# Down-projection of two token groups as seven block products

## What was changed

In the first 15 blocks the down tiles of token groups one and two (96 matmuls) become seven products of a two by two block scheme: the block's weights are split by hidden tile and by half of the outputs, the hidden values by hidden tile and token group. Each product is four tiles of three matmuls. GpSimd forms the four weight sums, DVE the four hidden-value sums; ACT and DVE split both. DVE adds four tiles of each product into `hT` or into the common term, which it adds into `hT` during the last block. Products run in pairs on the same PSUM banks, the second of a pair accumulating onto the first in some places. Group zero keeps its eight tiles. The remainder of the next up weights moves from DVE to GpSimd. Some semaphores elsewhere are merged, and the scratch area of dynamic DMAs is set to 512.

```diff
 # DVE
-                    hidden(b)
-                    if not is_last(b):
-                        add(b, range(0, KT))
-                        up_weights(b + 1)
-                        add(b, range(KT, 3 * KT))
+                    if is_last(b):
+                        for m in range(4):
+                            hidden(b, (m,))
+                            combine(m)
...
+                    s_lower(b, (S1, S3))
+                    hidden(b, (0, 1))
+                    s_lower(b, (S2,))
+                    hidden(b, (2, 3))
+                    s_lower(b, (S4,))
+                    t_first(b)
+                    hidden(b, (5,))
+                    t_others(b)
+                    for n in (T1, T3, T2, T4):
+                        add(b, range(2 * n, 2 * n + 2))
+                        t_lower(b, n)
+                    add_products(b)
...
+                def t_others(b):
+                    dve.tensor_tensor(b12, b22, b12, ALU.subtract).then_inc(t_ok.sem, 1)
+                    dve.wait_ge(t_ok.sem, t_ok.n(b, T1))
+                    dve.tensor_tensor(b22, b22, b11, ALU.subtract).then_inc(t_ok.sem, 1)
+                    dve.wait_ge(t_ok.sem, t_ok.n(b, T2))
+                    dve.tensor_tensor(b21, b21, b22, ALU.subtract).then_inc(t_ok.sem, 1)
+
+                def t_lower(b, n):
+                    hi, lo = t_parts(n)
+                    dve.wait_ge(st_hi_ok.sem, st_hi_ok.n(b, 4 + n))
+                    dve.tensor_tensor(lo, t_sum(n), hi.bitcast(F32), ALU.subtract).then_inc(st_lo_ok.sem, 1)
...
+                def add_product(b, first, banks, to):
+
+                    for m in range(4):
+                        dve.wait_ge(dn_full.sem, dn_full.n(b, first + m))
...
+                        src, dst = bank[banks[m]][:, 0:384], to(m)
...
+                            dve.tensor_tensor(dst, dst, src, ALU.add).then_inc(dn_add.sem, 1)
+
+                def add_products(b):
+                    add_product(b, F1, SET_A, lambda m: common[:, m])
+                    add_product(b, F2, SET_A, lambda m: hT[:, m, one])
+                    add_product(b, F5, SET_B, lambda m: hT[:, 4 + m, two])
+                    add_product(b, F7, SET_A, lambda m: hT[:, 4 + m, two])
+                    add_product(b, F3, SET_B, lambda m: hT[:, m, two])
+                    add_product(b, F4, SET_A, lambda m: hT[:, 4 + m, one])
+                    add_product(b, F6, SET_B, lambda m: common[:, m])
 # ACT
-                    hidden(b)
-                    if not is_last(b):
-                        up_weights(b + 1)
...
+                    s_upper(b, (S4,))
+                    hidden(b, (4, 5))
+                    t_upper(b)
+                    up_weights(b + 1)
 # GpSimd
+                def sums(b):
+
+                    for h in range(2):
+                        pool.wait_ge(dn_in[h].sem, dn_in[h].n(b, 15))
+                    if not is_first(b):
+                        pool.wait_ge(st_lo_ok.sem, st_lo_ok.n(b - 1, S4))
+                    pool.tensor_tensor(s32[:, 0], d_stage[:, 0, 512:1024], d_stage[:, 1, 512:1024], ALU.add).then_inc(s_ok.sem, 1)
+                    pool.tensor_tensor(s32[:, 1], d_stage[:, 0, 0:512], d_stage[:, 0, 512:1024], ALU.subtract).then_inc(s_ok.sem, 1)
...
+                def up_weights(b):
+                    for h in range(2):
+                        pool.wait_ge(uwh.sem, uwh.n(b, h))
+                        pool.tensor_tensor(uw_lo[:, h], w_stage[:, h], uw_hi[:, h].bitcast(F32), ALU.subtract).then_inc(uwl.sem, 1)
+
+                def body(b):
+                    sums(b)
+                    up_weights(b + 1)
 # TensorE
-                        down(b, range(3 * KT))
+                        down_first(b)
+                        down_products(b)
...
+                def down_products(b):
+
+                    b11_, b21_, b22_ = ((u_hi[:, h, g], u_lo[:, h, g]) for h, g in ((0, one), (1, one), (1, two)))
+                    pe.wait_ge(u_lo_ok.sem, u_lo_ok.n(b, 1))
+                    for m in range(4):
+                        pe.wait_ge(dn_add.sem, dn_add.n(b, 2 + m))
+                        product(b, plain(0, 0), b11_, SET_A, m, True)
+                    pe.wait_ge(u_lo_ok.sem, u_lo_ok.n(b, 3))
+                    for m in range(4):
+                        pe.wait_ge(dn_add.sem, dn_add.n(b, F1 + m))
+                        product(b, plain(1, 0), b21_, SET_A, m, False)
...
+                    for m in range(4):
+                        pe.wait_ge(dn_add.sem, dn_add.n(b, F2 + m))
+                        product(b, summed(S3), t_parts(T3), SET_A, m, True)
...
```

More of the change, by code:

```diff
@@ L162, in phase_project @@
         par_t, par_ok = sem("par_t"), sem("par_ok")
-        x_sq, x_ln, x_rstd, x_scaled = sem("x_sq"), sem("x_ln"), sem("x_rstd"), sem("x_scaled")
+        x_stat, x_scaled = sem("x_stat", 3), sem("x_scaled")
         x_turned, x_gained = sem("x_turned"), sem("x_gained", 2)
@@ L168, in phase_project @@
         acc_full, acc_read = sem("acc_full", 3), sem("acc_read", 3)
-        d_ok, d_fix, mixed = sem("d_ok"), sem("d_fix"), sem("mixed")
-        sq_ok, sum_ok, ln_ok, rs_ok, nrm_ok = (sem(n) for n in ("sq_ok", "sum_ok", "ln_ok", "rs_ok", "nrm_ok"))
+        mixed = sem("mixed", 3)
+        sq_ok, sum_ok, rs_ok, nrm_ok = sem("sq_ok"), sem("sum_ok"), sem("rs_ok", 2), sem("nrm_ok")
         low = sem("low_rank")
@@ L257, in _ @@
                 for t in range(NT):
-                    pool.wait_ge(x_rstd.sem, x_rstd.n(t))
+                    pool.wait_ge(x_stat.sem, x_stat.n(t, 2))
                     pool.tensor_scalar(x_scl[t % 2], x_tok[t % NX], stat[:, t:t + 1], 1.0, ALU.mult, ALU.mult).then_inc(x_scaled.sem, 1)
@@ L298, in head_rstd @@
                         act.wait_ge(sum_ok.sem, sum_ok.n(k))
-                        act.activation(nsq[:, g, 0:n], bank[6 + k % 2][:, 0:n], ACT.Ln, bias=eps[:, 0:1], scale=1.0 / HD).then_inc(ln_ok.sem, 1)
-                        act.wait_ge(ln_ok.sem, ln_ok.n(k))
+                        act.activation(nsq[:, g, 0:n], bank[6 + k % 2][:, 0:n], ACT.Ln, bias=eps[:, 0:1], scale=1.0 / HD).then_inc(rs_ok.sem, 1)
+                        act.wait_ge(rs_ok.sem, rs_ok.n(k, 0))
                         act.activation(nsq[:, g, 0:n], nsq[:, g, 0:n], ACT.Exp, scale=-0.5).then_inc(rs_ok.sem, 1)
@@ L314, in _ @@
                         act.wait_ge(x_turned.sem, x_turned.n(t - 2))
-                    act.activation(x_scl[b], x_tok[t % NX], ACT.Square, accum_out=stat[:, t:t + 1]).then_inc(x_sq.sem, 1)
-                    act.wait_ge(x_sq.sem, x_sq.n(t))
+                    act.activation(x_scl[b], x_tok[t % NX], ACT.Square, accum_out=stat[:, t:t + 1]).then_inc(x_stat.sem, 1)
+                    act.wait_ge(x_stat.sem, x_stat.n(t, 0))
                     act.activation(stat[:, t:t + 1], stat[:, t:t + 1], ACT.Ln, bias=eps[:, 0:1],
-                                   scale=1.0 / D_MODEL).then_inc(x_ln.sem, 1)
-                    act.wait_ge(x_ln.sem, x_ln.n(t))
-                    act.activation(stat[:, t:t + 1], stat[:, t:t + 1], ACT.Exp, scale=-0.5).then_inc(x_rstd.sem, 1)
+                                   scale=1.0 / D_MODEL).then_inc(x_stat.sem, 1)
+                    act.wait_ge(x_stat.sem, x_stat.n(t, 1))
+                    act.activation(stat[:, t:t + 1], stat[:, t:t + 1], ACT.Exp, scale=-0.5).then_inc(x_stat.sem, 1)
                     if t >= 2:
@@ L345, in _ @@
                 for n, (v, scale) in enumerate(((proj[0:64, 12, PAD:T], -2.0), (proj[:, 13, PAD:T], -1.0))):
-                    act.wait_ge(mixed.sem, mixed.n(n))
+                    act.wait_ge(mixed.sem, mixed.n(n, 2))
                     act.activation(v, v, ACT.Exp, scale=scale).then_inc(low.sem, 1)
@@ L438, in mix @@
                     dve.tensor_copy(last_p[:, 0, bass.ds(u, 1)], pu[:, S0 - 1:S0])
[L439 to L442, removed]
+                    dve.tensor_copy(last_p[:, 1, bass.ds(u, 1)], pu[:, T - 1:T]).then_inc(mixed.sem, 1)
+                    dve.wait_ge(mixed.sem, mixed.n(pos - 5, 0))
+                    dve.tensor_tensor(diff[:, S0:S0 + 1], par[:, bass.ds(u, 1)], pu[:, S0:S0 + 1], ALU.subtract).then_inc(mixed.sem, 1)
+                    dve.wait_ge(mixed.sem, mixed.n(pos - 5, 1))
                     dve.scalar_tensor_tensor(out=pu[:, PAD:T], in0=diff[:, PAD:T], scalar=par[:, bass.ds(u + ROWS["mu"][0], 1)],
                                              in1=pu[:, PAD:T], op0=ALU.mult, op1=ALU.add).then_inc(mixed.sem, 1)
-                    dve.wait_ge(mixed.sem, mixed.n(pos - 5))
+                    dve.wait_ge(mixed.sem, mixed.n(pos - 5, 2))
                 def head_norm(m):
                     for g, (c, n) in enumerate(GROUPS):
-                        dve.wait_ge(rs_ok.sem, rs_ok.n(3 * m + g))
+                        dve.wait_ge(rs_ok.sem, rs_ok.n(3 * m + g, 1))
                         dve.scalar_tensor_tensor(out=proj[:, 14 + m, c:c + n], in0=proj[:, 14 + m, c:c + n],
@@ L551, in head_sums @@
                         if k >= 2:
```

(213 more changed lines are left out.)

## The program it belongs to

```python
D_MODEL, D_FF = 1024, 4096
def block_output(x, o_r, o_a, attn_out_norm, w_out, norm2, w_up, w_down):
    o_a = rms_norm(o_a, attn_out_norm)
    h = x + jnp.concatenate([o_r, o_a], axis=-1) @ w_out
    u = rms_norm(h, norm2) @ w_up
    return h + jnp.square(jax.nn.relu(u)) @ w_down
```

## Baseline

| | before |
|---|---|
| time, median of 3 (lowest to highest) | 1499.59 us (1498.15 to 1502.11) |
| profiled execution: its time, its span | 1500.57 us, 1498.8 us |
| PE busy | 1453.0 us (97%) |
| DVE busy | 720.3 us (48%) |
| ACT busy | 555.3 us (37%) |
| POOL busy | 159.9 us (11%), none of it after the norm that precedes the MLP |
| mean granted TensorE clock | 0.988 |

### Profiler output for the unedited kernel

One profiled execution on the slowest core, in us unless ns is written; L12 is line 12 of the kernel. 1 busy time (PEld: TensorE's weight loads), 2 busy tenths in 40 slices (PEclk: granted clock), 3 DMA queues, 4 the chain that ended last, 5 costly groups with the idle time before them and its releaser, 6 DMA issues.

```text
span 1498.8 us, 37105 instructions
## 1 busy us (share of the span) xinstructions
PE 1453.0 (97%) x15784; PEld 1384.5 (92%) x15784; DVE 720.3 (48%) x1216; ACT 555.3 (37%) x1105; POOL 159.9 (11%) x172
## 2 busy tenths in 40 slices
PE   6999999899999999899899999999999999999998
PEld 5999999878888777799899999999999999999998
DVE  6114333567878774434554334543344443454335
ACT  7444211456665655523422232223322233222321
POOL 3000000223444331311000000000000000000000
PEclk9999999999999999999999999999999999999999
DMA  7121110000000002211211101101011011111003
GB/s 197 51 52 39 46 42 29 22 4 4 4 5 4 18 18 73 78 57 43 85 57 29 55 28 56 56 28 56 28 56 56 28 46 38 56 50 34 28 1 120
DMA packets 82201, 66.60 MB, mean 44 GB/s; under 512 B 14625, under 2 KB 74187, under 8 KB 82091
## 3 DMA queue, kind: packets, MB, share of 16 engines
q1 hardware_dynamic: 80187, 64.39, 14.6%
q10 hardware_dynamic: 1840, 0.53, 0.2%
q0 software_dynamic: 64, 0.03, 0.0%
HBM read 59.55 MB, written 5.44 MB: 43 GB/s over the span
## 4 chain that ended last, share of the span: by engine, by line
PE 51%; DVE 0%; ACT 0%; issue 0%
PE bank L118 17%; PE bank L116 17%; PE bank L117 17%; PE bank L2539 1%; DVE xn L2248 0%; ACT upper L2255 0%; DVE proj L2467 0%; DVE a_low L2261 0%; PE bank L2226 0%; ACT proj L2236 0%; DVE hT L2456 0%; ACT proj L2238 0%; DVE r_low L2261 0%
## 5 line engine op out<-in xcount | busy, mean ns | idle before, releaser
L116 PE MATMUL bank<-upper,w_first 128*128 128x384 f32 (+1 forms) x840 | 276.2, 329 | 4.3 <-DVE a_low L2261 2.9
L118 PE MATMUL bank<-upper,w_first 128*128 128x384 f32 (+1 forms) x840 | 274.7, 327 | 0.0
L2456 DVE TENSOR_TENSOR hT<-hT,bank 128x384 f32<-128x384 f32 (+1 forms) x384 | 198.6, 530 | 122.2 <-PE bank L118 119.6
L116 PE MATMUL bank<-u_hi,dw_hi 128*128 128x384 f32 (+1 forms) x768 | 250.7, 326 | 0.0
L118 PE MATMUL bank<-u_hi,dw_lo 128*128 128x384 f32 (+1 forms) x768 | 250.4, 326 | 0.0
L117 PE MATMUL bank<-u_lo,dw_hi 128*128 128x384 f32 (+1 forms) x768 | 250.2, 326 | 0.0
L2449 DVE TENSOR_TENSOR u_lo<-xn,u_hi 128x320 fp32r<-128x320 f32 (+1 forms) x96 | 51.6, 537 | 294.3 <-ACT u_hi L2411 294.3
L116 PEld LDWEIGHTS bank<-upper,w_first 128*128 128x128 f32 x840 | 158.3, 188 | 5.6 <-DVE a_low L2261 3.2
L118 PEld LDWEIGHTS bank<-upper,w_first 128*128 128x128 f32 x840 | 158.2, 188 | 0.0
L2393 ACT ACTIVATE dw_hi<-proj 128x1024 fp32r<-128x1024 f32 x32 | 32.2, 1054 | 303.7 <-PE bank L118 303.0
L116 PEld LDWEIGHTS bank<-u_hi,dw_hi 128*128 128x128 f32 x768 | 144.2, 188 | 0.0
(11 more groups left out here) (341 smaller groups left out, 2549.0 us busy)
## 6 DMA issues: line engine op xcount, KB each, us to landing
w_stage<-in_w_up SPq DMA_DIRECT2D x32, 512.0 KB, 4.7
proj<-in_w_down SPq DMA_DIRECT2D x32, 512.0 KB, 4.0
proj<-in_x SPq DMA_DIRECT2D x18, 512.0 KB, 5.2
w_stage<-in_w_in SPq DMA_DIRECT2D x16, 512.0 KB, 3.7
w_stage<-in_w_in SPq DMA_DIRECT2D x8, 256.0 KB, 4.2
out_y_prompt<-w_stage SPq DMA_DIRECT2D x4, 512.0 KB, 2.9
w_stage<-in_w_out SPq DMA_DIRECT2D x6, 256.0 KB, 3.1
w_stage<-in_w_out SPq DMA_DIRECT2D x12, 128.0 KB, 3.3
```

The source lines that it names most:

```text
L116: pe.matmul(out, hi, x_hi, start=first, stop=False)
L118: return pe.matmul(out, lo, x_hi, start=False, stop=last)
L2456: dve.tensor_tensor(hT[:, m, c:c + n], hT[:, m, c:c + n], bank[dn_bank(b, j)][:, 0:n], ALU.add).then_inc(dn_add.sem, 1)
```

## On the chip

The kernel now needs 3.7% more time.

The changed kernel takes 1555.8 us (median of 4 runs, 1553.03 to 1558.06), against 1499.32 us for the kernel before: a ratio of 1.0373, 95% interval 1.0351 to 1.0395, so 56.5 us more.

What follows compares the result with a forecast made beforehand. TensorE was taken to bound the down-projection before; after, its wait for VectorE's adds makes the down stage 2.7 us longer, 40 us in 15 blocks, taken as 34 for missed collisions: 1534 us, range 1486 to 1560.

Steps and rivals of the forecast that it cites:

- The saving: Down-projection: 96 matmuls of 384 columns become 84, saving 2.08 us a block, 31 us in all, if TensorE doesn't wait.
- The wait: Down stage: product two needs VectorE's four adds of product one; alone, this wait leaves a gain of 0.9 us a block.
- The collisions: Down stage: GpSimd's work falls on VectorE's four remainders; three lose 1 to 1.5 us each, product two starts near 14 us.
- The rule read from one held operation before the change: A VectorE operation with both inputs in SBUF is held until GpSimd's ends: 1.55 us for about 0.68 us.
- VectorE's chain alone: Down stage without GpSimd collisions: product two may start at about 10.3 us, while TensorE is free at 9.1 us.
- Some collisions will miss: Down stage: some GpSimd operations miss VectorE's remainders, so the loss of 40 us in 15 blocks is taken as 34.

## Review

### Why the prediction was right

The change made the kernel 56.5 us slower because GpSimd's operations hold VectorE's remainders in the down stage, TensorE waits for the adds that stand behind them, and its clock halves after the wait. With GpSimd's work put behind these remainders, and nothing else changed, the kernel took 1477.4 us instead of 1555.8 us, and was 1.5% faster than before the change.

- *The saving.* Twelve matmuls fewer a block at 0.173 us, 2.08 us a block or 31 us in all, were expected. With GpSimd put later, a block takes 45.9 us instead of 47.4 us (its weight split starts 45.92 us apart), so 1.5 us of the 2.08 us are there. The pause left before product two takes nearly all of the rest: its first matmul starts 0.61 us after the one before it, and the next 0.28 us later, where the pitch is 0.173 us each time: 0.54 us more in all.
- *The wait.* Product two was expected to wait for VectorE's adds of product one, which stand behind the remainders. The trace names these adds as what ended the wait, 3.1 us in a block. With the remainders made behind these adds that wait was gone and the kernel took 1476.6 us, though the collisions shrank there too.
- *The collisions.* Three of the four remainders were expected to lose 1 to 1.5 us each. They lost 1.9, 1.4 and 0.3 us, together 3.5 us: the sum was right, the single sizes were not. The start of product two agrees: 13.1 us after the up matmuls, against 9.6 us with GpSimd's work put later. The rule read from one held operation before the change was right: with both inputs in SBUF, VectorE stands until GpSimd's operation ends. The Trainium skill states that such an operation contends with a GpSimd operation that reads SBUF, under an exclusive lock ("SBUF — State Buffer", section "Who interferes with whom"), and that one with at most one SBUF input, outside the 2-port modes, does not. The trace agrees on both, with 2.44 us against 0.55 us for the remainders and 0.87 against 0.88 us for pairs of adds from PSUM.
- *VectorE's chain alone.* Without collisions, product two was expected to start at 10.3 us. With GpSimd's work put later it started at 9.6 us, so the chain was forecast 0.7 us too long. That is most of the distance between the forecast start near 14 us and the measured 13.1 us.
- *Some collisions will miss.* This was the discount from 40 us to 34 us, and its reason was wrong. GpSimd's weight split starts 17.19 us after its engine went idle in all 14 blocks of the loop, and the second held remainder took 1.92 to 1.94 us in all 15 blocks: the order of the work repeats, so a collision that happens once happens each time.
- *What the sum lacked.* The wait was forecast slightly too long, and yet the time came out 22 us above the forecast. The missing term is TensorE's clock: after the wait it is granted half. With sixteen useless matmuls in the wait the kernel took 1532.7 us, so the half clock costs about 23 us.

Some of the closeness is luck. The 1532.7 us lie within 2 us of the forecast of 1534 us because two errors work against each other, a wait forecast too long by 0.9 us a block and a discount for misses that never came. And the measured 1555.8 us stay within the range, whose upper end is 1560 us, although no term of the sum stood for the clock.

By block, for the typical one of 51.0 us: waits of 3.9 us and 1.5 us of half clock, less 2.1 us saved, make 3.3 us of the 3.6 us lost; the restarts after the two waits, 0.28 us from the first matmul to the second instead of 0.173 us, are 0.2 us more.

### What to carry to other kernels

Work moved to GpSimd is not free for VectorE: check when it runs, and which VectorE operations with two SBUF inputs stand there with a consumer behind them. Order VectorE's queue by what TensorE needs next, so that what can be held comes after what is waited for. Price a wait of TensorE by the matmuls after it as well: its granted clock counts, and not the idle time alone.

### What the runs showed of the hardware

- A held VectorE operation looks busy. The same 1543 operations of DVE show 923.7 us of busy time in the changed kernel and 863.1 us with GpSimd's work put behind the remainders, though the busy share is 59% in both. The slowest remainder of 2.44 us contains 1.9 us in which it stood.
- A wait of 3.1 us cost a clock that fell, in one block, during the wait, and in another 1.3 us after work had resumed (product two began at 1170.86 us, and the pitch grew between 1172.18 and 1172.42 us). The same wait cost about 2.2 us in the first case and 1.5 us in the second: the longer blocks, 51.7 or 51.8 us, are three of the 13 intervals between 805 and 1471 us.
- GpSimd is slowed by the meeting as well: two subtractions of 1024 columns took 5.05 us beside the remainders and 4.76 us behind them, and a weight sum of 512 columns 1.57 us and 1.30 us.
